# Where the large tensors begin in a partition: a decoder trunk with expert gathers, tensors moved to multiples of 256 bytes

## The chip, the cores and the metric

One core of a Trainium2 chip runs the whole program. The time is that of one execution on the device in microseconds; lower is better. The median of three runs stands for a kernel.

## What is computed

Two layers of a decoder trunk on 256 tokens of width 1024, in float32. The first layer mixes the tokens by attention (eight MLA heads and eight MoBA heads behind one input projection), the second by a Conformer convolution with 31 taps; behind each mixing step stands a PEER layer, which takes nearly all the time:

```python
def one_chunk(xc):                                   # 128 tokens
    q = (xc @ w_q).reshape(PEER_TOKEN_CHUNK, PEER_HEADS, 2, PEER_D_HALF)
    s = jnp.einsum('thcd,hcnd->thcn', q, subkeys)    # scores of 2 x 128 keys a head
    s_top, i_top = lax.top_k(s, PEER_TOPK)
    ...
    best, pos = lax.top_k(cand, PEER_TOPK)           # 16 of 256 pairs
    idx = jnp.take_along_axis(cand_idx, pos, axis=-1)
    g = jax.nn.softmax(best, axis=-1)
    u = u_tab[idx]
    act = jax.nn.gelu(jnp.einsum('td,thkd->thk', xc, u), approximate=False)
    v = v_tab[idx]
    return jnp.einsum('thk,thkd->td', (g * act).astype(v_tab.dtype), v)
```

Each token has 8 heads x 16 experts, each expert a row u and a row v of 1024 floats. That is 256 tokens x 128 experts x 8 KB, 268 MB for a layer and 537 MB in all, fetched from DRAM by index.

## The kernel before

The tables u and v lie side by side in DRAM, so that an expert is one row of 2048 floats (8192 bytes). The work is cut into 4 phases (2 layers x 2 tiles of 128 tokens) of 128 slots, 512 slots in all. A slot gathers 128 rows, one into each partition: 32 tokens x 4 heads at a time. The gathers land in `ring`, which has 7 places of 8192 bytes in each partition (`row(b)`, line 251) and behind them room for the scores of the keys.

Four engines work on a slot in turn, and a loop over all 512 slots is written out on each of them:

- POOL waits until a place of the ring is free (`ring_free`) and the indices of the slot's round are known (`routed`), and issues the gather (line 638).
- VectorE waits for the row (`row_in`) and makes the dot products of u with the tokens in one operation (`dots`, line 1723; the left operand is `xnr`, a part of `xns`). Between slots it does the top-k of the next round, and taps of the convolution.
- ScalarE makes the GELU and the weights (`weigh_slot`, line 1117 is its helper).
- TensorE multiplies the weights with v in four 32-column matmuls that add up in `ypsum` (`add_slot`, line 645 is its helper), and with that hands the place back.

Beside the gathers, SP loads the weights: the heads' query weights and keys (9216 bytes in each partition, `load_head`, line 513) into rooms called head, head2 and parts of `arena`, the projections, and the weights of the convolution into `arena`. In the second layer the heads are streamed through three rooms, `stream = [acc_room, head, head2]`, in this order.

Where a tensor lies is set by the order in which `sb(...)` is called: each follows the one before it, at the next multiple of 32 bytes in every partition. Ahead of the first lie 2048 reserved bytes and four constants at 32 bytes each, so the first tensor begins at 2176. With the sizes of the kernel the starts before are

```
ident 2176   x 7712   hT 15904   xns 20000   head 32288   head2 41504
ring 50720   arena 116256   qq 220832        (x to arena: 32 behind a multiple of 256)
```

`cols` is 1236 bytes long and `iota16` 64, `ident32` 128 and `ident16` 256; x, hT, xns, the heads and the ring are multiples of 1024 long. Inside `arena` the parts of the attention and of the convolution share the place; all of them are multiples of 256 bytes long but `uT` (9152 bytes) and the small `sums` at the end. `acc_room` lies behind `uT`, 91,072 bytes into the arena.

Of the kernel before, what the change touches and what calls it, by code (L numbers as in the profile page):

```python
# [6 lines left out]
P = 128  # L7
SEQ, D = 256, 1024
TILES = SEQ // P
# [15 lines left out]
KEYS, TOPK, HALF = 128, 16, 128  # L25
EXPERTS = KEYS * KEYS
NF = ROPE // 2 + HD // 2
# [9 lines left out]
GROUPS = P // QT  # L37
PER_GROUP = HEADS // QUAD
ROUNDS = GROUPS * PER_GROUP
# [3 lines left out]
RING = 7  # L43
# [11 lines left out]
COLS = C_TAPS + KD * TAPS  # L55
# [111 lines left out]
HEAD_W = KD * 2 * HALF + 2 * KEYS  # L167
# [54 lines left out]
def build(nc, x_in, pos_in, cols_in, const_in, mask_in, w_in, w_uq, w_ukv, w_out, c_in, c_out, c_bout,  # L222
          heads_in, gains_in, table, out):
    f32, bf16, i32, u32 = mybir.dt.float32, mybir.dt.bfloat16, mybir.dt.int32, mybir.dt.uint32
    ALU, ACT, AX = mybir.AluOpType, mybir.ActivationFunctionType, mybir.AxisListType
    ctx = ExitStack()
    with ctx:
        def sb(name, words, dt=f32):
            return ctx.enter_context(nc.sbuf_tensor(name, [P, words], dt))
# [1 line left out]
        def sem(name):  # L231
            return ctx.enter_context(nc.semaphore(name))

        ident = sb("ident", P)
        ident16 = sb("ident16", P, bf16)
        ident32 = sb("ident32", QT)
        rep = sb("rep", GROUPS * P)
        mask16 = sb("mask16", SEQ, bf16)
        iota16 = sb("iota16", TOPK)
        cols = sb("cols", COLS)  # L240
        trig = sb("trig", TILES * 2 * NF)
        x = sb("x", TILES * D)
        hT = sb("hT", D)
        xns = sb("xns", 3 * D)
        head, head2 = sb("head", HEAD_W), sb("head2", HEAD_W)
        ring = sb("ring", RING * 2 * D + ROUNDS * 2 * KEYS)

        def xt(t):
            return x[:, t * D:(t + 1) * D]
# [15 lines left out]
                    mqT=HEADS // 2 * P, qT=HEADS * P, pp=4 * SEQ, o=D, sums=2 * ATTN_HEADS)  # L265
        conv_size = dict(cin=KD * 2 * D, cout=KD * CHUNK, uT=KD * (TAPS - 1 + SEQ), acc=D, v=D)
        arena = sb("arena", max(sum(size.values()), sum(conv_size.values())))
        at, part = 0, {}
        for k, n in size.items():
            if k == "tiles":  # L270
# [1676 lines left out]
```

## Time and profile before

| | |
|---|---|
| median of three runs | 1513.63 us (1512.15 to 1514.04) |
| span of the profiled execution, first to last instruction | 1509.5 us |
| busy: TensorE / VectorE / ScalarE / GpSimd | 1054.8 / 1085.8 / 615.4 / 594.1 us |
| moved by DMA | 603.29 MB, mean 400 GB/s |
| of it gathers, issued by POOL | 536.90 MB |
| of it loads and stores, issued by SP | 64.74 MB |

The profile is of one execution on the chip. Times are microseconds unless marked ns. PE is TensorE's matmuls, PEld its loads of weights, DVE VectorE, ACT ScalarE, POOL GpSimd, SP SyncE; "Lxxx" is the line of the kernel. The sixteen DMA engines take up packets: a packet is one piece of one partition, and "share of 16 engines" is the time that the packets took against sixteen times the length of the stretch. Packets can overlap a little at their ends, so a share can be over 100%.

### The profile page before, as it was taken

The page shows a single profiled execution, that of the slowest core. Times are in us where ns is not written, and L with a number is a line of the kernel's source. Part 1 is how long each engine was busy: PE and PEld are TensorE (multiplying, and loading weights), DVE is VectorE, ACT ScalarE, POOL GpSimd, SP SyncE. Part 2 cuts the span into 40 slices and gives each one's busy share as a digit, 9 for nine tenths or more (in the row PEclk, how much of TensorE's full clock was granted, in tenths as well). Part 3 has the DMA queues.
Part 4 walks back from the last instruction along what each step waited for, and adds up shares of the span by engine and source line. Part 5 has one row for each costly group of instructions (what it writes and reads, how often), then busy time and mean ns, then how long its engine had stood idle before and what let it go on. Part 6 is the DMA issues. An engine that isn't in the chain of part 4 may idle for free.

```text
span 1509.5 us, 21077 instructions
## 1 busy us (share of the span) xinstructions
PE 1054.8 (70%) x6888; PEld 531.7 (35%) x6888; DVE 1085.8 (72%) x2923; ACT 615.4 (41%) x1856; POOL 594.1 (39%) x517
## 2 busy tenths in 40 slices
PE   9999876777766777666777777676777554444546
PEld 5645432333433454332344455333234311101103
DVE  5448668776645799998656778698786676666784
ACT  2424455552424436554244435354344433233321
POOL 0014344443333455453433345254343444444442
PEclk9999886668877788676887788566789755556557
DMA  9539999999999999999999999999999999999996
GB/s 388 242 144 392 419 419 403 418 415 410 419 422 420 420 408 420 418 414 394 406 420 420 404 419 417 421 415 395 405 420 419 419 419 420 420 420 420 419 418 287
DMA packets 82793, 603.29 MB, mean 400 GB/s; under 512 B 9750, under 2 KB 10518, under 8 KB 12284
## 3 DMA queue, kind: packets, MB, share of 16 engines
q0 software_dynamic: 73872, 536.90, 86.5%
q1 hardware_dynamic: 7852, 64.74, 10.6%
q8 instruction: 54, 0.88, 0.2%
q10 hardware_dynamic: 960, 0.31, 0.1%
q14 instruction: 55, 0.45, 0.1%
HBM read 600.87 MB, written 1.05 MB: 399 GB/s over the span
## 4 chain that ended last, share of the span: by engine, by line
DMA 38%; PE 21%; DVE 19%; issue 13%; ACT 7%; POOL 2%; SPq 0%; DVEq 0%; POOLq 0%; ACTq 0%
DMA ring<-table_dram,idx 37%; PE bank L645 8%; DVE ring L1723 7%; PE ypsum L645 6%; PE qpsum L645 4%; ACT L1117 2%; POOL ring L638 2%; DVE arena L1590 1%; PE spsum L645 1%; DVE topi L1639 1%; ACT wts L1117 1%; ACT gel L1117 1%; DMA ring<-w_in_dram 1%; ACT ring L1117 1%; DVE eq L1640 1%
## 5 line engine op out<-in xcount | busy, mean ns | idle before, releaser
L638 POOL DMA_INDIRECT ring<-table_dram,idx x511 | 591.5, 1158 | 895.6 <-PE ypsum L645 540.9
L1723 DVE CUSTOM_DVE_ANT_0 ring<-xns,ring 128x1024 f32<-128x1024 f32 x512 | 622.2, 1221 | 294.9 <-DMA ring<-table_dram,idx 291.0
L645 PE MATMUL ypsum<-ring,wts 128*32 128x256 f32 x4096 | 424.8, 505 | 414.8 <-ACT wts L1117 413.7
L1117 ACT ACTIVATE gel<-dot 128x1 f32<-128x1 f32 x512 | 103.2, 202 | 718.5 <-DVE dot L1723 717.0
L645 PEld LDWEIGHTS ypsum<-ring,wts 128*32 128x32 f32 x4096 | 96.8, 125 | 659.8 <-ACT wts L1117 606.4
L1117 ACT ACTIVATE wts<-gident,gel 128x32 f32<-128x32 f32 x512 | 164.6, 321 | 17.4
L1117 ACT ACT_TABLE_LOAD x83 | 106.5, 1283 | 5.3 <-issue 3.9
L645 PE MATMUL qpsum<-arena,hT 128*128 128x256 f32 (+1 forms) x416 | 99.9, 416 | 2.9 <-ACT hT L1117 2.4
L645 PE MATMUL qpsum<-arena 128*128 128x128 f32 x372 | 89.4, 380 | 0.0
L1590 DVE SCALAR_TENSOR_TENSOR arena<-arena,cols 128x128 f32<-128x128 f32 x300 | 88.2, 345 | 0.6
L645 PEld LDWEIGHTS qpsum<-arena 128*128 128x128 f32 x372 | 67.9, 259 | 53.2 <-ACT arena L1117 45.1
L645 PEld LDWEIGHTS qpsum<-arena,hT 128*128 128x128 f32 (+1 forms) x416 | 72.6, 195 | 26.4 <-issue 12.0
L645 PE MATMUL bank<-hT,arena 128*128 128x128 f32 x512 | 77.2, 313 | 2.8 <-issue 2.8
L645 PEld LDWEIGHTS bank<-hT,arena 128*128 128x128 f32 x512 | 70.6, 221 | 18.2 <-issue 18.2
L1117 ACT ACTIVATE arena<-ident,cols 128x128 f32<-128x128 f32 x186 | 64.2, 388 | 10.2 <-PE qpsum L645 9.7
L645 PE MATMUL qpsum<-head,hT 128*128 128x256 f32 (+1 forms) x224 | 57.1, 422 | 0.2 <-ACT hT L1117 0.2
L645 PE MATMUL bank<-arena,hT 128*128 128x512 f32 x96 | 51.8, 689 | 7.3 <-issue 7.2
L645 PE MATMUL bank<-arena 128*128 128x64 f32 (+5 forms) x200 | 55.1, 399 | 0.8 <-DVE arena L1542 0.5
L1117 ACT ACTIVATE ring<-spsum 32x256 f32<-32x256 f32 (+1 forms) x121 | 45.2, 374 | 2.5 <-PE spsum L645 0.9
L645 PEld LDWEIGHTS qpsum<-head,hT 128*128 128x128 f32 (+1 forms) x224 | 40.4, 194 | 12.8 <-issue 7.0
L645 PEld LDWEIGHTS bank<-arena 128*128 128x128 f32 (+2 forms) x200 | 36.2, 230 | 20.5 <-issue 15.5
L1723 DVE DVE_READ_ACCUMULATOR2_ANT dot<- 128x1 f32 x512 | 41.6, 81 | 0.0
(199 smaller groups left out, 1039.0 us busy)
## 6 DMA issues: line engine op xcount, KB each, us to landing
arena<-heads_dram SPq DMA_DIRECT2D x12, 1152.0 KB, 9.5
head<-heads_dram SPq DMA_DIRECT2D x8, 1152.0 KB, 9.9
arena<-c_in_dram SPq DMA_DIRECT2D x4, 2048.0 KB, 17.0
ring<-table_dram,idx POOLq DMA_INDIRECT x511, 13.0
ring<-w_in_dram SPq DMA_DIRECT2D x3, 2048.0 KB, 17.9
arena<-c_out_dram SPq DMA_DIRECT2D x6, 1024.0 KB, 7.7
arena<-w_out_dram SPq DMA_DIRECT2D x1, 4096.0 KB, 37.8
arena<-heads_dram SPq DMA_DIRECT2D x1, 3456.0 KB, 16.1
```

The source lines that it names most:

```text
L638: pool.indirect_dma_start(out=row(b), out_offset=None, in_=table[:, :], in_offset=bass.IndirectOffsetOnAxis(ap=idx[R % 2][:, k:k + 1], axi ...
L645: return nc.tensor.matmul(o_, l, r, start=start, stop=stop, **kw)
L1117: return nc.scalar.activation(out_, in_, func, **kw)
L1590: own.did(V.scalar_tensor_tensor(out=acc[:, c, :], in0=uT[:, c, k + t * P:k + (t + 1) * P], scalar=cols[:, C_TAPS + c * TAPS + k:C_TAPS + ...
L1639: own.did(V.max_index(topi_[:, c, 0:8], top_[:, c, 0:8], from_[:, c, :]))
L1640: own.did(V.match_replace(sc2_[:, c, :], top_[:, c, 0:8], from_[:, c, :], low))
L1723: V.tensor_tensor_reduce(out=u, in0=xnr[G % 2], in1=u, scale=1.0, scalar=0.0, op0=ALU.mult, op1=ALU.add, accum_out=dot[:, k:k + 1]).then_i ...
```

## The change

The order of the `sb` calls is another one: `ident32` stays at the front, and behind it come at once ring, the head rooms, xns, hT, x and arena; ident, ident16, rep, mask16, iota16, cols and trig come behind arena. Nothing else differs: the same sizes, instructions, waits and transfers. The starts are then

```
ident32 2176   ring 2304   head 67840   head2 77056   xns 86272   hT 98560
x 102656   arena 110848   ident 215424   qq 220832   (ring to arena: multiples of 256)
```

```diff
-        ident = sb("ident", P)
-        ident16 = sb("ident16", P, bf16)
         ident32 = sb("ident32", QT)
-        rep = sb("rep", GROUPS * P)
-        mask16 = sb("mask16", SEQ, bf16)
-        iota16 = sb("iota16", TOPK)
-        cols = sb("cols", COLS)
-        trig = sb("trig", TILES * 2 * NF)
+        ring = sb("ring", RING * 2 * D + ROUNDS * 2 * KEYS)
+        head, head2 = sb("head", HEAD_W), sb("head2", HEAD_W)
+        xns = sb("xns", 3 * D)
+        hT = sb("hT", D)
         x = sb("x", TILES * D)
-        hT = sb("hT", D)
-        xns = sb("xns", 3 * D)
-        head, head2 = sb("head", HEAD_W), sb("head2", HEAD_W)
-        ring = sb("ring", RING * 2 * D + ROUNDS * 2 * KEYS)
...
         arena = sb("arena", max(sum(size.values()), sum(conv_size.values())))
+        ident = sb("ident", P)
+        ident16 = sb("ident16", P, bf16)
+        rep = sb("rep", GROUPS * P)
+        mask16 = sb("mask16", SEQ, bf16)
+        iota16 = sb("iota16", TOPK)
+        cols = sb("cols", COLS)
+        trig = sb("trig", TILES * 2 * NF)
```

## Rows read from the trace of the kernel before

**Rows 1.** The page, the span in 40 equal slices: DMA busy tenths and rate.

```profile
DMA  9539999999999999999999999999999999999996
GB/s 388 242 144 392 419 419 403 418 415 410 419 422 420 420 408 420 418 414 394 406 420 420 404 419 417 421 415 395 405 420 419 419 419 420 420 420 420 419 418 287
```

**Rows 2.** The page: span, busy time of each engine, share of the span.

```profile
span 1509.5 us, 21077 instructions
PE 1054.8 (70%) x6888; PEld 531.7 (35%) x6888; DVE 1085.8 (72%) x2923; ACT 615.4 (41%) x1856; POOL 594.1 (39%) x517
```

**Rows 3.** Stretches: busy time of each engine, granted clock, DMA share, GB/s.

```profile
0.00:105.00 105.00, 98.14 (x432) 57.25 (x433) 51.28 (x226) 30.96 (x89) 0.20 (x4) 1.00 0.65 257
...
1100.00:1420.00 320.00, 177.38 (x1244) 64.96 (x1244) 229.35 (x567) 117.05 (x360) 136.70 (x127) 0.64 1.01 419
```

**Rows 4.** The page, DMA queues: packets, MB, share of 16 engines.

```profile
DMA packets 82793, 603.29 MB, mean 400 GB/s; under 512 B 9750, under 2 KB 10518, under 8 KB 12284
q0 software_dynamic: 73872, 536.90, 86.5%
q1 hardware_dynamic: 7852, 64.74, 10.6%
```

**Rows 5.** Ring tile: duration ns min/median/max, first and last start us.

```profile
L1723 DVE CUSTOM_DVE_ANT_0 ring<-xns,ring x512: 1160/1224/1256, 111.1 to 1500.7; 128x1024 f32<-128x1024 f32 x171
L638 POOL DMA_INDIRECT ring<-table_dram,idx x511: 932/967/2188, 105.2 to 1486.6; - x171
```

**Rows 6.** Waits: who waited for whom, us in total, times, longest.

```profile
POOL ring L638 <- PE ypsum L645: 540.9, 266, 8.4
...
DVE ring L1723 <- DMA ring<-table_dram,idx: 291.0, 220, 6.2
```

**Rows 7.** The page, the chain that ended last: shares by engine.

```profile
DMA 38%; PE 21%; DVE 19%; issue 13%; ACT 7%; POOL 2%; SPq 0%; DVEq 0%; POOLq 0%; ACTq 0%
```

**Rows 8.** DMA view, 1120 to 1420 us: packets, MB, share of 16 engines.

```profile
DMA packets 17256, 125.74 MB, mean 419 GB/s; under 512 B 1916, under 2 KB 1916, under 8 KB 1917
q0 software_dynamic: 17234, 125.50, 101.0%
```

**Rows 9.** DMA view, 929 to 941 us: three heads in one load.

```profile
q1 hardware_dynamic: 126, 3.48, 67.6%
```

**Rows 10.** Timeline of SP's queue, 460 to 830 us: issues of loads.

```profile
731.04 25.90 SPq L513 DMA_DIRECT2D arena<-heads_dram  x2
767.90 13.96 SPq L513 DMA_DIRECT2D head<-heads_dram  x2
794.74 0.33 SPq L513 DMA_DIRECT2D arena<-heads_dram  x1
807.26 0.33 SPq L513 DMA_DIRECT2D head<-heads_dram  x1
```

**Rows 11.** DMA view, 733 to 739, 758.8 to 764.4, 797 to 802.4 us.

```profile
q1 hardware_dynamic: 119, 1.10, 43.9%
...
q1 hardware_dynamic: 114, 1.05, 45.0%
...
q1 hardware_dynamic: 110, 1.01, 45.0%
```

**Rows 12.** DMA view, 769.8 to 776, 783.8 to 789.2, 809.2 to 815.6, 489.4 to 495.

```profile
q1 hardware_dynamic: 122, 1.12, 43.5%
...
q1 hardware_dynamic: 110, 1.01, 44.9%
...
q1 hardware_dynamic: 126, 1.16, 43.5%
...
q1 hardware_dynamic: 111, 1.02, 43.7%
```

**Rows 13.** Groups by line: times, busy us, mean ns, idle before.

```profile
L1639 DVE FIND_INDEX8 topi<-top,ring 128x8 uint32<-128x128 f32 x62 | 17.7, 285 | 0.3 <-issue 0.3
L1651 DVE FIND_INDEX8 topi<-top,eq 128x8 uint32<-128x128 f32 x64 | 17.5, 285 | 0.2 <-issue 0.2
L1647 DVE MAX8 top<-eq 128x8 f32<-128x128 f32 x64 | 15.4, 282 | 0.2 <-DVE eq L1640 0.2
L1635 DVE MAX8 top<-ring 128x8 f32<-128x128 f32 x62 | 15.0, 283 | 11.7 <-ACT ring L1117 11.7
L1661 DVE MAX8 best<-eq 128x8 f32<-128x256 f32 x32 | 13.7, 428 | 4.7
L1663 DVE FIND_INDEX8 pos<-best,eq 128x8 uint32<-128x256 f32 x32 | 13.4, 419 | 0.0
L1667 DVE MAX8 best<-ring 128x8 f32<-128x256 f32 x31 | 13.1, 422 | 0.0
L1669 DVE FIND_INDEX8 pos<-best,ring 128x8 uint32<-128x256 f32 x31 | 13.0, 419 | 0.0
```

## Prediction before the result

> **What bounds the kernel now.** I read the slices of the page first. From the fourth slice on the DMA engines are busy in nine tenths of every slice, and the rate stands at 417 to 422 GB/s in 24 of the 35 slices from the fifth to the thirty-ninth; the other eleven lie between 394 and 415 [rows 1]. No compute engine comes near that: VectorE has 1085.8 us of 1509.5 [rows 2]. Then the table by stretches: in the last third, 1100 to 1420 us, the rate is 419 GB/s with a DMA share of 1.01, although VectorE is busy for only 229 of 320 us and TensorE for 177 [rows 3]. So the rate is not asked for by an engine, it is what the queues give. Next the queues: the gathers (q0) carry 536.9 of 603 MB [rows 4], and they run from 105.2 to 1486.6 us [rows 5]. The waits say how the engines hang on that: VectorE waited 291 us for gathered rows, in 220 waits, while POOL, which issues them, waited 541 us for TensorE to hand back a place of the ring [rows 6]. With seven places the ring is full of transfers under way, so POOL's wait costs nothing as long as the DMA engines have the other rows to move. In the chain that ended last, DMA has the largest share, 38% [rows 7].
>
> What can be saved on is therefore the time of one gathered row. A row is 128 packets of 8192 bytes, one for each partition; 512 rows are 536.9 MB, and at 419.5 GB/s they fill 1280 us (2.50 us for a row). Those 1280 us are the stretch on which a shorter packet pays in full; outside it, there are 128 us ahead of 105 us and behind 1487 us, and some 100 us in between for the loads of weights and for gaps.
>
> **The change, part by part.** *What it does to addresses.* Nothing is added to or taken from the program: the same instructions, waits and transfers in the same order. Only the places move. Before, x, hT, xns, head, head2, ring and arena all begin 32 bytes behind a multiple of 256; after, all at a multiple. Every part of a ring row, a head room and nearly every part of the arena is a multiple of 256 bytes long, so they follow. The exception is acc_room, the first of the three rooms of the streamed heads: it lies 2288 words of uT further, at 224 before and at 192 after. The small constants move from the front to the back and stay at multiples of 32; from qq on nothing moves.
>
> *The gathers.* A packet of 8192 bytes that starts at 32 touches 33 blocks of 256 bytes, a packet at 0 touches 32. No transfer of this size at a multiple of 256 stands in the trace of before, so I bound what that can be worth. The upper bound: in 1120 to 1420 us the gathers' packets took 101.0% of 16 engines for 125.50 MB [rows 8]. That is 4848 us for 15,320 packets of 8192 bytes, 316.4 ns each at most (the small packets are in it). Packets of 27,648 bytes took 67.6% of 12 us x 16 engines for 126, so 1030.1 ns [rows 9], and packets of 9216 bytes took some 353.2 ns (below). Between these two, 18,432 bytes cost 676.9 ns, 36.7 ns for 1000 bytes; 8192 bytes then cost 300.8 ns, and at most 15.6 ns of a gather's packet do not grow with its bytes. One block more for a whole packet can sit only in those 15.6 ns. If all of it went, 4.9% of 1280 us, 63 us, would go; that is the end no edit of addresses can pass. The lower bound: none of it goes, 0 us. Nothing in the edit adds a byte or a packet, but I keep the loss that the last rival prices.
>
> *Which value.* The nearest rows are the loads of the streamed heads, because they are the same transfer, 128 packets of 9216 bytes from the same tensor beside the same gathers, to two starts: 224 for acc_room, 32 for head and head2. The issue rows tell which load is which: two to the arena from 731 us, two to head rooms from 768 us, one to the arena at 795 us, one to a head room at 807 us [rows 10]. To acc_room: 43.9% of 6 us x 16 for 119 packets, 354.1 ns; 45.0% of 5.6 us for 114, 353.7; 45.0% of 5.4 us for 110, 353.5: mean 353.8 ns [rows 11]. To head and head2: 43.5% of 6.2 us for 122, 353.7; 44.9% of 5.4 us for 110, 352.7; 43.5% of 6.4 us for 126, 353.5; 43.7% of 5.6 us for 111, 352.8: mean 353.2 ns [rows 12]. The share is rounded to 0.05%, 0.4 ns in each, so 192 bytes in the start are worth about 0.6 ns, hardly more than the reading error. Going from 32 to 0 is a step a sixth as long: 0.1 ns if it goes by the distance, 0.6 ns if a start at zero is a class of its own of about that size. I take 0.3 ns of 316: 0.1% of 1280 us, **1.2 us**. Both ends, 0 and 15.6 ns, stay for the rivals.
>
> *The loads on SP's queue and the inputs.* These have the same offsets and move 64.74 MB, 12% of the gathers' bytes [rows 4]; by the same 0.1%, under 0.2 us. The first 105 us run at 257 GB/s with a DMA share of 0.65 [rows 3], so those loads mostly wait for other things.
>
> *The engines' operands.* The same VectorE operation on the same shape reads the ring (offset 32) in one row and eq (offset 160) in another: MAX8 of 128x128 took 283 and 282 ns, FIND_INDEX8 285 and 285; on 128x256 MAX8 took 422 and 428, FIND_INDEX8 419 and 419 [rows 13]. So moving operands by 32 bytes is priced at 0; the widest difference, 6 ns of 428, is 1.4%. For ScalarE and TensorE no such pair stands in the rows; the same 1.4% of their busy time either way lies beside the gathers, which hide it. If that cover were gone, 1.4% of VectorE's 1086 us would be 15 us.
>
> **The sum.** Span 1509.5 us less 1.2 us is 1508.3. The span stands 4.1 us under the median of the three runs, 1513.63 us, which have the time around the span in them; with the same 4.1 us the forecast is **1512.4 us**.
>
> A measurement of this kernel can tell about 0.2%, 3.0 us, from no change (the three runs lie 1.9 us apart). The forecast is inside that.
>
> **The rivals.**
>
> *First: a start off the block costs one more step of 32 bytes in each packet.* By the slope above 32 bytes are 1.17 ns, 0.37% of 316.4 ns; of 1280 us that is 4.7 us, so 1508.9 us. For it: an extra block per packet is a cost that every gather and every load would have paid, so nothing in the trace of before contrasts with it. Against it: if the unused bytes ahead of the start were paid for, acc_room (224) would cost 192 bytes more than head (32), 7.0 ns by the slope, and the rows show 0.6.
>
> The Trainium skill, "DMA: Bandwidth & Descriptors", section "How a descriptor splits into AXI transactions", says that a descriptor that does not start at a multiple of 256 bytes begins its first transaction at the boundary below, and that the bytes ahead of its start are fetched and paid for. By that rule a gather's packet would have 257 steps of 32 bytes instead of 256, and the sum would be this rival's 1508.9 us. The rule as stated is one of reading; here the reading side is the table in DRAM, whose rows are 8192 bytes long, and the change moves the writing side alone; rows 11 and 12 do not agree with carrying it over.
>
> *Second: a large part of the fixed cost of a packet belongs to its broken ends.* Half of 15.6 ns, 7.8 ns or 2.5% of 1280 us, would be 32 us: 1482 us. For it: the plateau of 419 GB/s is below the 27.2 GB/s for each of 16 engines (435) that the slope gives, and the difference is not explained by the trace. Against it: the same fixed cost would then vary with the start, and between 224 and 32 it does so by 0.6 ns.
>
> *Third, slower: VectorE's dot products meet the writes more often.* Row and xnr now begin at the same multiples as the incoming writes. One dot took 1160 to 1256 ns, 1224 in the middle [rows 5]. If all took the longest, 32 ns are lost in each. Where the rate is at its plateau this is hidden, since VectorE waits for rows there; in the eleven slices below it, 415 us or 166 rows, it is not: 5.3 us, 1518.9 us. It passes 0.2% from 18 ns a dot on. Against it: the VectorE pairs of rows 13, and that both operands had the same distance from a multiple before as well.
>
> *Fourth: the change does not do what it says.* If something ahead of the ring were of another length, all starts would be off again by the same amount for all, and the time would be that of before, 1513.6 us. The sizes speak against it: 2048 reserved bytes, four constants at 32 bytes each and ident32's 128 make 2304, nine times 256.
>
> **How the numbers follow.** The forecast (no change that can be told, 1509.5 to 1516) gets 0.48; the first rival 0.26; the second 0.08; the third 0.12; the fourth 0.06. Predicted is the likeliest, 1512.4 us. The range goes from 1506.0 us, which takes in the first rival with the spread of the runs, to 1517.0 us, which takes in the forecast, the fourth and part of the third; the second and most of the third are left out. Faster by over 0.2%: the first and the second, 0.34. Slower: 0.12. Within: 0.54.
>
> **What would show it.** In the trace of after, the plateau between 1120 and 1420 us: 419 to 420 GB/s and about 316 ns a packet if I am right, 421 GB/s and 315 ns by the first rival, 429 by the second. The head loads (0) against acc_room (192): under 1 ns apart if I am right. The dot's median at 1224 ns, or near 1256 by the third. What would make me wrong: a cost that any start off a multiple pays alike, 32 as well as 224; no row of before can show that one.

## The result, and the profile after

The changed kernel takes 1491.38 us, median of four runs (1487.69 to 1492.69), against 1513.1 us before (four runs): a ratio of 0.9861, 95% interval 0.9846 to 0.9876, so 21.7 us faster. The forecast was 1512.4 us with a range down to 1506.0; the time lies 14.6 us below that.

The page of the kernel after, its span, slices and queues (DMA busy in tenths, GB/s of each fortieth of the span):

```profile
span 1485.9 us, 21077 instructions
PE 1044.9 (70%) x6888; PEld 525.7 (35%) x6888; DVE 1085.2 (73%) x2923; ACT 615.4 (41%) x1856; POOL 602.1 (41%) x517
DMA  9539999999999999999999999999999999999997
GB/s 398 243 138 399 426 425 415 426 426 420 426 427 427 427 406 418 419 425 404 409 427 426 409 425 414 426 414 419 420 424 426 422 426 426 427 427 427 426 426 300
DMA packets 82793, 603.29 MB, mean 406 GB/s; under 512 B 9750, under 2 KB 10518, under 8 KB 12284
```

Instructions, packets and bytes are those of before to the last one [rows 2, 4]. The plateau has risen from 417 to 422 GB/s [rows 1] to 424 to 427, and nothing else on the page has moved by more than a per cent or so. VectorE is busy for the same time.

The DMA view over the same length of time in both kernels, 1250 to 1390 us, where hardly anything but gathers runs (queue, packets, MB, share of 16 engines). Before:

```profile
DMA packets 8060, 58.74 MB, mean 420 GB/s; under 512 B 893, under 2 KB 893, under 8 KB 894
q0 software_dynamic: 8051, 58.65, 101.0%
```

After:

```profile
DMA packets 8199, 59.71 MB, mean 427 GB/s; under 512 B 913, under 2 KB 913, under 8 KB 914
q0 software_dynamic: 8188, 59.61, 100.9%
```

The engines are as busy as they were and move 1.6% more. In 140 us x 16 engines, 58.65 MB are one packet of 8192 bytes per 312.9 ns, 59.61 MB one per 307.8: **5.1 ns a packet** (the last digit of the megabytes is worth 0.05 ns). By the prediction's sum, which counts the share of over 100% in, the two are 316.0 and 310.6 ns. Each engine has 65,536 / 16 = 4096 such packets to move, which is 20.9 us of the 21.7.

The other rows answer as follows. The ring tile (ns min/median/max, first and last start) has the same dot product in the middle, and the gathers run from 104.3 to 1463.4 us, 22.3 us shorter than before [rows 5]:

```profile
L1723 DVE CUSTOM_DVE_ANT_0 ring<-xns,ring x512: 1161/1224/1294, 110.0 to 1477.2; 128x1024 f32<-128x1024 f32 x171
L638 POOL DMA_INDIRECT ring<-table_dram,idx x511: 932/947/2224, 104.3 to 1463.4; - x171
```

The waits (us, times, longest) are shorter on both sides of the ring, VectorE's for rows by 23 us, POOL's for places by 38 [rows 6]:

```profile
POOL ring L638 <- PE ypsum L645: 503.3, 253, 8.0
...
DVE ring L1723 <- DMA ring<-table_dram,idx: 267.7, 207, 6.1
```

And VectorE reads the ring as fast as it did at 32, and eq, which has not moved, as before [rows 13] (groups by line; mean ns behind the comma):

```profile
L1639 DVE FIND_INDEX8 topi<-top,ring 128x8 uint32<-128x128 f32 x62 | 17.7, 285 | 0.3 <-issue 0.3
...
L1651 DVE FIND_INDEX8 topi<-top,eq 128x8 uint32<-128x128 f32 x64 | 17.5, 285 | 0.2 <-issue 0.2
...
L1647 DVE MAX8 top<-eq 128x8 f32<-128x128 f32 x64 | 15.4, 283 | 0.2 <-DVE eq L1640 0.2
...
L1635 DVE MAX8 top<-ring 128x8 f32<-128x128 f32 x62 | 15.0, 283 | 12.0 <-ACT ring L1117 11.9
...
L1667 DVE MAX8 best<-ring 128x8 f32<-128x256 f32 x31 | 13.1, 422 | 0.0
```

So the gain is in the packets. The experiments ask which tensors it comes from, which starts pay, what a start costs, and which side of the transfer it is. Three theories go through what was expected of the runs. A: a packet pays when its start is no multiple of 64 bytes. B: every start off a multiple of 256 pays. C: the gain lies in the new order of the tensors and not in their starts. In the code below, a constant that is put ahead of a tensor has left its other place; such lines are not shown.

### The profile page after: what moved, and what is told of

Read it like the earlier page. It is cut to its first block, busy times and chain, and to the rows that moved or that the text cites. A ratio compares the mean times of both kernels' runs of the same rounds, so it can differ in the third digit from the quotient of the medians.

```text
span 1485.9 us, 21077 instructions
## 1 busy us (share of the span) xinstructions
PE 1044.9 (70%) x6888; PEld 525.7 (35%) x6888; DVE 1085.2 (73%) x2923; ACT 615.4 (41%) x1856; POOL 602.1 (41%) x517
## 4 chain that ended last, share of the span: by engine, by line
DMA 37%; PE 23%; DVE 20%; issue 13%; ACT 6%; POOL 1%; SPq 0%; DVEq 0%; POOLq 0%; ACTq 0%
DMA ring<-table_dram,idx 35%; PE bank L645 9%; DVE ring L1723 8%; PE ypsum L645 6%; PE qpsum L645 5%; ACT L1117 2%; DVE arena L1590 2%; PE spsum L645 2%; POOL ring L638 1%; DVE topi L1639 1%; ACT wts L1117 1%; ACT gel L1117 1%; DMA ring<-w_in_dram 1%; ACT ring L1117 1%; DVE eq L1640 1%
## 5 line engine op out<-in xcount | busy, mean ns | idle before, releaser
L638 POOL DMA_INDIRECT ring<-table_dram,idx x511 | 599.2, 1173 | 864.7 <-PE ypsum L645 503.3
L645 PE MATMUL ypsum<-ring,wts 128*32 128x256 f32 x4096 | 420.0, 501 | 403.2 <-ACT wts L1117 401.8
L645 PE MATMUL qpsum<-arena 128*128 128x128 f32 x372 | 85.7, 368 | 0.0
L645 PEld LDWEIGHTS qpsum<-arena 128*128 128x128 f32 x372 | 64.9, 248 | 50.9 <-ACT arena L1117 42.3
```

The costliest lines, as they stand in the source:

```text
L638: pool.indirect_dma_start(out=row(b), out_offset=None, in_=table[:, :], in_offset=bass.IndirectOffsetOnAxis(ap=idx[R % 2][:, k:k + 1], axi ...
L645: return nc.tensor.matmul(o_, l, r, start=start, stop=stop, **kw)
```

## Experiments: which tensor

**Ring alone.** `cols` and `iota16` are put between ring and heads, so that the ring stays at a multiple of 256 and the rest begins at 32.

```diff
         ident32 = sb("ident32", QT)
         ring = sb("ring", RING * 2 * D + ROUNDS * 2 * KEYS)
+        cols = sb("cols", COLS)
+        iota16 = sb("iota16", TOPK)
         head, head2 = sb("head", HEAD_W), sb("head2", HEAD_W)
```

> Ring at a multiple of 256, head rooms, rows, inputs and arena 32 behind one. Theory A: the gathers keep their gain, 512 rows x 41 ns = 21 us, and the loads lose theirs, some 5000 packets x 5 ns over 16 engines = 1.5 us: about 1493 us. If the gain came from the heads, the inputs or the operands of the engines in the arena: near 1512 us.

1490.55 us, ratio 0.9859 (0.9839 to 0.9879): the whole gain, and the loads' starts at 32 cost nothing that can be measured as long as the ring is at 0.

**All but the ring.** The rest first, at multiples of 256; then `cols`, `iota16` and `top`, and the ring 32 behind a multiple.

```diff
         ident32 = sb("ident32", QT)
-        ring = sb("ring", RING * 2 * D + ROUNDS * 2 * KEYS)
         head, head2 = sb("head", HEAD_W), sb("head2", HEAD_W)
...
         arena = sb("arena", max(sum(size.values()), sum(conv_size.values())))
+        cols = sb("cols", COLS)
+        iota16 = sb("iota16", TOPK)
+        top = sb("top", 2 * TOPK)
+        ring = sb("ring", RING * 2 * D + ROUNDS * 2 * KEYS)
```

> The other half: ring 32 behind a multiple of 256, all else at multiples of 256. Theory A: only the loads gain, 1.5 us: about 1511.5 us, plateau 419 GB/s. If the gain came from elsewhere than the ring: near 1493 us.

1509.98 us, ratio 0.9991 (0.9981 to 1.0). Same stretch and view as above, ring alone at 0, then ring alone at 32:

```profile
q0 software_dynamic: 8191, 59.64, 100.9%
```

```profile
q0 software_dynamic: 8050, 58.63, 101.0%
```

The rate goes with the ring's start alone. The two halves also show who bears the loss. The heads' loads, 9216 bytes a packet, run beside the gathers; here are the two to head and head2 in each kernel (q1: packets, MB, share). The issues on SP's queue tell which load is which, first with the ring at 0, then with the ring at 32 (`load_head` is line 514 in both):

```profile
760.04 12.09 SPq L514 DMA_DIRECT2D head<-heads_dram  x2
```

```profile
729.82 22.94 SPq L514 DMA_DIRECT2D arena<-heads_dram  x2
766.17 12.97 SPq L514 DMA_DIRECT2D head<-heads_dram  x2
```

Ring at 0, loads to 32, in 762.2 to 767.4 and 774 to 779.2 us:

```profile
q1 hardware_dynamic: 109, 1.00, 45.5%
...
q1 hardware_dynamic: 108, 1.00, 45.0%
```

Ring at 32, loads to 0, in 768.4 to 773.9 and 781 to 787 us, then the load to acc_room (192) in 754.6 to 759.9:

```profile
q1 hardware_dynamic: 110, 1.01, 43.7%
...
q1 hardware_dynamic: 125, 1.15, 45.5%
...
q1 hardware_dynamic: 110, 1.01, 45.9%
```

45.5% of 5.2 us x 16 for 109 packets are 347.3 ns, the next 346.7. With the ring at 32 they are 349.6, 349.4 and 353.8 ns. In the kernel after, loads to acc_room (192) and to head rooms (0) are alike (747.7 to 753 and 758.4 to 764 us):

```profile
q1 hardware_dynamic: 109, 1.00, 44.6%
...
q1 hardware_dynamic: 117, 1.08, 45.3%
```

That is 347.0 and 346.9 ns. So among gathers that start at 0 a load's own start, 0, 32 or 192, makes no difference that can be read. Among gathers that start at 32 every load is longer: by 2 to 3 ns if it starts at 0, and by 6 to 7 if it does not (353.8 ns at 192 here; 353.2 at 32 and 353.8 at 224 in the kernel before [rows 11, 12]). The loss thus goes with the traffic that fills the engines; where that traffic starts off a multiple, a load's own start adds some 4 ns. Moving the ring alone takes the whole 6 ns off a load's packet, though its own start may still be off a multiple.

## Experiments: which starts

The order of the changed kernel is kept, and the start of all large tensors is moved by one or two constants ahead of the ring.

**64** (`iota16` as well ahead of the ring):

```diff
         ident32 = sb("ident32", QT)
+        iota16 = sb("iota16", TOPK)
         ring = sb("ring", RING * 2 * D + ROUNDS * 2 * KEYS)
```

> Every large tensor starts 64 bytes behind a multiple of 256 (order as in the changed kernel, iota16 ahead of the ring as well). Theory A, a packet pays some 5 ns when its start is no multiple of 64 bytes: as fast as the changed kernel, about 1491 us, plateau 426 GB/s. Theory B, every start off a multiple of 256 pays: about 1512 us, plateau 419. Theory C, the gain is in the new order of the tensors and not in their starts: about 1491 us, as by A.

**96** (`cols` in the place of `ident32`):

```diff
-        ident32 = sb("ident32", QT)
+        cols = sb("cols", COLS)
         ring = sb("ring", RING * 2 * D + ROUNDS * 2 * KEYS)
```

> The same order, every large tensor 96 bytes behind a multiple of 256, so 32 behind a multiple of 64 (cols ahead of the ring). Theory A and B: back to about 1512 us, plateau 419 GB/s, gathers' packets some 5 ns longer than in the changed kernel. Theory C, the order of the tensors: 1491 us.

**128** (nothing ahead of the ring):

```diff
-        ident32 = sb("ident32", QT)
         ring = sb("ring", RING * 2 * D + ROUNDS * 2 * KEYS)
```

> Every large tensor 128 bytes behind a multiple of 256. Any start off a multiple of 256 pays, the same or less the further it is from 32: 1504 to 1508 us, as with 64 and 96, plateau near 421 GB/s. If 128 is the step that counts and 64 and 96 paid because they break it: 1491 us, plateau 426, packets of 309 ns.

**192** (`iota16` in the place of `ident32`):

```diff
-        ident32 = sb("ident32", QT)
+        iota16 = sb("iota16", TOPK)
         ring = sb("ring", RING * 2 * D + ROUNDS * 2 * KEYS)
```

> Every large tensor 192 bytes behind a multiple of 256. Any start off a multiple of 256 pays: about 1507 us, 421 GB/s. In the changed kernel the loads to acc_room start at 192 and took 347 ns a packet, no longer than those at 0; if that was the start and not the quiet neighbours: 1491 us, 426 GB/s.

**224** (`cols` as well):

```diff
         ident32 = sb("ident32", QT)
+        cols = sb("cols", COLS)
         ring = sb("ring", RING * 2 * D + ROUNDS * 2 * KEYS)
```

> Every large tensor 224 bytes behind a multiple of 256, so that a gather's packet has 32 bytes in its first block and 224 in its last, the mirror of 32. If the short last block is what is paid most (a start at 32 leaves 32 bytes in it): as with 64, 96 and 128, about 1507 us, 421 GB/s. If first and last count alike: as with 32, about 1512 us, 419.5.

**512** (`ident16` as well; before that the ring stood at 9 x 256, an odd multiple):

```diff
         ident32 = sb("ident32", QT)
+        ident16 = sb("ident16", P, bf16)
         ring = sb("ring", RING * 2 * D + ROUNDS * 2 * KEYS)
```

> As the changed kernel, all large tensors one step of 256 bytes further, at multiples of 512 (ident16 ahead of the ring as well). If 256 is the whole rule: 1491 us. If a wider block is written: some us faster, up to the 6 ns a packet that are left over the slope, 25 us.

**4** (ring alone, the rest at multiples of 256; `tiny` holds e_sum and e_inv in one tensor):

```diff
+        top = sb("top", 2 * TOPK)
+        ring = sb("ring", RING * 2 * D + ROUNDS * 2 * KEYS + 8)[:, 1:1 + RING * 2 * D + ROUNDS * 2 * KEYS]
...
-        e_sum = sb("e_sum", 1)
-        e_inv = sb("e_inv", 1)
+        tiny = sb("tiny", 2)
+        e_sum = tiny[:, 0:1]
+        e_inv = tiny[:, 1:2]
```

> The ring's rows start 4 bytes behind a multiple of 256, all other large tensors at multiples of 256. If a broken first block is what is paid: as with the ring at 32 and the rest at 0, 1510 us. If a start inside a step of 32 bytes costs one more step in each packet (1.2 ns): 5 us more, 1515 us. If it shifts every step and costs in each: far slower, over 1560 us.

The same view of the same 140 us, one fence each: 64,

```profile
q0 software_dynamic: 8086, 58.86, 101.1%
```

96,

```profile
q0 software_dynamic: 8080, 58.86, 101.1%
```

128,

```profile
q0 software_dynamic: 8089, 58.87, 101.1%
```

192,

```profile
q0 software_dynamic: 8084, 58.86, 101.1%
```

224,

```profile
q0 software_dynamic: 8052, 58.63, 101.1%
```

512,

```profile
q0 software_dynamic: 8190, 59.64, 100.9%
```

and 4:

```profile
q0 software_dynamic: 8022, 58.42, 101.0%
```

The time of one packet is again 140 us x 16 x 8192 bytes by the megabytes:

| start behind a multiple of 256 | first and last piece of a packet | ns a packet | median us | ratio to before (95%) |
|---|---|---|---|---|
| 0 (changed kernel) | 256, 256 | 307.8 | 1491.38 | 0.9861 (0.9846 to 0.9876) |
| 0, at multiples of 512 | 256, 256 | 307.7 | 1490.64 | 0.9861 (0.9845 to 0.9878) |
| 64 | 192, 64 | 311.8 | 1507.18 | 0.9968 (0.9955 to 0.998) |
| 96 | 160, 96 | 311.8 | 1506.75 | 0.9964 (0.9952 to 0.9977) |
| 128 | 128, 128 | 311.7 | 1507.37 | 0.997 (0.996 to 0.998) |
| 192 | 64, 192 | 311.8 | 1507.41 | 0.9977 (0.9966 to 0.9987) |
| 32 (before) | 224, 32 | 312.9 | 1511.4 to 1513.1 | 1 |
| 32, ring alone | 224, 32 | 313.0 | 1509.98 | 0.9991 (0.9981 to 1.0) |
| 224 | 32, 224 | 313.0 | 1512.85 | 1.0007 (0.9997 to 1.0016) |
| 4, ring alone | 252, 4 | 314.1 | 1514.69 | 1.0018 (1.0008 to 1.0027) |

Theory A, multiples of 64, falls with the starts at 64, 128 and 192; theory C, the order of the tensors, with all five in the new order that are not fast. Theory B stands in its form that any start off a multiple of 256 pays, but not all pay alike: 4.0 ns where no piece is shorter than 64 bytes, whatever lies in front or behind; 5.1 to 5.2 ns where a piece of 32 bytes is left, at the front or at the end; 6.3 ns with one of 4 bytes. The steps between these are 1.1 to 1.2 ns. 4.0 ns on 4096 packets are 16.4 us; 1491.4 and 16.4 make 1507.8, and the medians of these four kernels lie at 1506.8 to 1507.4. The start at 4 can be read in another way too: it is the only one inside a step of 32 bytes, and one more such step in each packet, 1.17 ns by the prediction's slope, would give the same 5 us. No run here separates that from the shorter piece. Multiples of 512 give nothing further.

## Experiments: which side, and how long a packet

**Reading instead of writing.** The table begins 32 bytes later in DRAM; the ring stays at a multiple of 256.

```diff
                 pool.indirect_dma_start(
                     out=row(b), out_offset=None, in_=table[:, :],
-                    in_offset=bass.IndirectOffsetOnAxis(ap=idx[R % 2][:, k:k + 1], axis=0)).then_inc(row_in[b], 16)
+                    element_offset=8, in_offset=bass.IndirectOffsetOnAxis(ap=idx[R % 2][:, k:k + 1], axis=0)).then_inc(row_in[b], 16)
...
-        "table": np.concatenate([a["peer_u"], a["peer_v"]], axis=2).reshape(LAYERS * EXPERTS, 2 * D),
+        "table": np.concatenate([np.zeros(8, f), np.concatenate([a["peer_u"], a["peer_v"]], axis=2).reshape(-1),
+                                 np.zeros(2 * D - 8, f)]).reshape(LAYERS * EXPERTS + 1, 2 * D),
```

> The changed kernel with the other side moved: the table begins 32 bytes later in DRAM, so that every gather reads from 32 behind a multiple of 256 and writes to a multiple of 256. If the bytes ahead of the start are fetched and paid for (one step of 32 bytes, 1.17 ns a packet): 5 us, 1496 us, 425 GB/s. If reading pays as writing does: 1512 us, 419. If reading pays nothing: 1491 us.

1489.99 us, ratio 0.9858 (0.9842 to 0.9875). The gathers of the same 140 us:

```profile
q0 software_dynamic: 8190, 59.65, 101.0%
```

59.65 MB, 307.6 ns a packet: reading from 32 bytes further on costs nothing; only the writing side pays. (That the table itself begins at a multiple of 256 in DRAM is taken for granted; no view shows its address.)

The Trainium skill, "DMA: Bandwidth & Descriptors", section "How a descriptor splits into AXI transactions", has the bytes ahead of a read's start fetched and paid for. Here 32 such bytes in front of 8192 do not show in the time, and the measurement decides.

**Packets of 4096 bytes.** Each row is gathered by two transfers, u and v apart; once with the changed kernel's starts, once with those of before. The two halves of the table lie one behind the other in DRAM for this (line not shown).

```diff
-                pool.indirect_dma_start(
-                    out=row(b), out_offset=None, in_=table[:, :],
-                    in_offset=bass.IndirectOffsetOnAxis(ap=idx[R % 2][:, k:k + 1], axis=0)).then_inc(row_in[b], 16)
+                for i in range(2):
+                    to = last_u_in if n == ALL_SLOTS - 1 and i == 0 else row_in[b]
+                    pool.indirect_dma_start(
+                        out=row(b)[:, i * D:(i + 1) * D], out_offset=None, in_=table[:, :], element_offset=i * LAYERS * EXPERTS * D,
+                        in_offset=bass.IndirectOffsetOnAxis(ap=idx[R % 2][:, k:k + 1], axis=0)).then_inc(to, 16)
...
-                    dve.wait_ge(row_in[b], 16 * (n // RING + 1))
+                    dve.wait_ge(row_in[b], 32 * (n // RING + 1))
```

> Each row gathered by two transfers of 4096 bytes a partition (u and v apart, the table's two halves stacked in DRAM), starts at multiples of 256. POOL issues two gathers of 1.16 us a slot, 2.3 us of a row's 2.45: just under it. Twice as many packets, each with its fixed cost of some 6 to 8 ns: 25 to 33 us more than the changed kernel, 1515 to 1525 us.

> The same two transfers a row, starts 32 behind a multiple of 256, as in the kernel before. If the loss is a fixed 5 ns a packet whatever its length: 2 x 21 us slower than the run with starts at multiples of 256, some 1560 us. If packets of 4096 bytes do not pay it (the loads of 4096 bytes took 159 ns before and after): within 5 us of that run.

1614.98 us (ratio 1.0709, 1.0654 to 1.0765) and 1622.15 us (1.0735, 1.0709 to 1.0761). The first is 90 us and more above what I expected of it, the second some 60. The likely reason, which no run of its own shows, is POOL: its 1024 issues are busy for 1137 us and wait 303 us more for nothing the profile shows (groups by line of the first):

```profile
L632 POOL DMA_INDIRECT ring<-table_dram,idx x1024 | 1137.0, 1110 | 460.1 <-issue 302.6 <-DVE idx L1677 103.7 <-PE ypsum L639 53.3
```

So the 7 us between the two medians don't price a packet. A stretch where the DMA engines are full does, 160 to 220 us. Starts at 0:

```profile
q0 software_dynamic: 6246, 22.75, 92.8%
q1 hardware_dynamic: 288, 2.36, 9.3%
```

Starts at 32:

```profile
q0 software_dynamic: 6092, 22.18, 92.5%
q1 hardware_dynamic: 288, 2.36, 9.5%
```

Take q1's share from 60 us x 16: 870.7 us for 5554 packets of 4096 bytes, 156.8 ns, against 868.8 us for 5415, 160.4 ns. A packet of half the length pays 3.6 ns, which lies between half of 5.1 and all of it, so this pair alone does not tell whether the loss goes by the packet or by its length. A longer packet helps. The load of three heads, 27,648 bytes a packet, took 1030.1 ns before, as the prediction worked out [rows 9]; in the run at multiples of 512, with gathers at a multiple beside it, its view in 921 to 931 us is:

```profile
q1 hardware_dynamic: 111, 3.07, 71.1%
```

71.1% of 10 us x 16 for 111 packets are 1024.9 ns: 5 ns less, no more than the 6 ns of a load's packet of 9216 bytes. Among these three lengths, from 8192 bytes up, the loss goes with the packet and not with its length; why 4096 bytes pay less stays open.

## Why the prediction was wrong

**What bounds the kernel** was read rightly: the rate followed the DMA engines at once, and 5.1 ns on 4096 packets of each engine account for 20.9 of the 21.7 us; the 1280 us of gathers were the stretch that pays in full.

**The step that failed is "Which value"**, which took 0.3 ns a packet; it measured 5.1. I took the loads to acc_room (224) and to the head rooms (32) for a near and a far start, and read from their 0.6 ns [rows 11, 12] that starts are worth next to nothing. They are mirror images: a packet at 32 ends with a piece of 32 bytes, a packet at 224 begins with one. The run with everything at 224 takes 313.0 ns a packet where 32 takes 312.9. Both sides of my comparison paid the same, so its difference could only be near zero. Besides, the two loads ran among gathers at 32, and in that company a load to 0 pays as well (349.6 ns with the ring at 32, against 347 with the ring at 0). The prediction named the gap at its end, a cost that any start off a multiple pays alike, and gave it too little weight. One of its signs came out as forecast all the same: after the change, loads to 0 and to 192 lie 0.1 ns apart. That speaks for nothing, since among gathers at 0 no start of a load showed.

**The bounds** were sound: 0 to 15.6 ns a packet, and 5.1 lies between, a third of the way up.

**The first rival** (1508.9 us, one step of 32 bytes, 1.17 ns) had the direction and a quarter of the size. A step of just that size is in the table, but on top of 4.0 ns: from 64 to 32 and from 32 to 4.

**The second rival**, that a large part of a packet's fixed cost belongs to its broken ends, came nearest: it took half of the 15.6 ns and gave 1482 us and 429 GB/s; measured were 5.1 ns, a third, 1491.4 us and 426 to 427 GB/s. That the cost hangs on the ends fits the table of starts; that it is a part of each packet's own does not fit the loads, which shared the loss of the gathers. Its chance of 0.08 rested on the comparison above: "between 224 and 32 it does so by 0.6 ns" is true and speaks neither for nor against it.

**The loads on SP's queue**: under 0.2 us was expected. With the ring at 32 the rest at 0 brought 0.9991 (0.9981 to 1.0), nothing to 3 us; with the ring at 0 the rest at 32 cost nothing to be seen. The heads' loads lost their 6 ns a packet as soon as the ring's start was moved; moving their own alone took off some 4.

**The engines' operands** at 0: as expected; MAX8, FIND_INDEX8 and the dot's median of 1224 ns are the same after, and the third rival (a dot near 1256) is out. The fourth (the change does nothing) is out by the packet times.

## What to carry to other kernels

Where the profile shows DMA engines full for most of the span, look at where the big destinations begin, not only at how long they are: here one reordering of allocations, with no byte of space, made every gathered packet 1.6% shorter. Align the tensor that takes most of the traffic first; the rest gained through it. And before two rows are taken as a contrast, ask whether the suspected cause is really absent from one of them: two starts off the block are not a test of the block.

## What was not expected of the hardware

What a load's broken block costs depends on its company: loads that began at 32 took 347.3 and 346.7 ns among gathers at 0, no more than loads at 0 (346.9), but 353.2 among gathers at 32 [rows 12], where loads at 0 took 349.6 and 349.4. The runs show that something is shared between the packets under way, not what it is. The price of a gather goes with the shortest piece that is left (4.0, 5.1 and 6.3 ns a packet for at least 64, 32 and 4 bytes), and the starts at 64 and 192, 32 and 224 show that it is the same at either end; for the 4 bytes the step of 32 is the other reading. A table read from 32 bytes further on cost nothing (307.6 ns against 307.8).
